# The key norm of an RWKV-7 layer: sums in eight columns, root on GpSimd, spread by products with the identity

## The diff under test

The squared keys become the stationary operand, in four blocks of 128 tokens, against two columns of the head matrix: the sums now lie with the tokens on the partitions, in eight columns (four blocks, two heads). VectorE clamps these, GpSimd raises them to the power -0.5 in place. A new job "kb" on bank 7 multiplies each column, broadcast over 64 columns, with the identity, which puts the inverse norm of every token under each of its head's features. VectorE then scales the keys by their gain and by this product in one instruction that reads PSUM. The wait of keys_by_values on bank 7 is now for "kb".

```diff
-        FILL = [("wa", 0), ("k",), ("kn",), ("r",), ("wa", 1)]
+        FILL = [("wa", 0), ("k",), ("kn",), ("r",), ("kb",), ("wa", 1)]
...
-        PREP_BANK = {"r": 6, "k": 6, "kn": 7, "w0": 6, "a0": 7, "w1": 7, "a1": 6}
+        PREP_BANK = {"r": 6, "k": 6, "kn": 7, "kb": 7, "w0": 6, "a0": 7, "w1": 7, "a1": 6}
...
                 b = open_job(pe, jb, ("kn", u))
                 pe.wait_ge(ksq_ready, u + 1)
-                nc.tensor.matmul(b[:, :], head_ones, kraw, start=True, stop=True).then_inc(full[jb[("kn", u)][0]], 1)
+                for m in range(NT):
+                    last = nc.tensor.matmul(b[:, 2 * m:2 * m + 2], kraw[:, m * P:(m + 1) * P], head_ones[:, ::HEAD], start=True, stop=True)
+                last.then_inc(full[jb[("kn", u)][0]], 1)
+            if piece[0] == "kb":
+
+                b = open_job(pe, jb, ("kb", u))
+                pe.wait_ge(knorm_root, u + 1)
+                for m in range(NT):
+                    for h in range(2):
+                        last = nc.tensor.matmul(b[half[h], m * P:(m + 1) * P], key_rstd[:, 2 * m + h:2 * m + h + 1].to_broadcast([P, HEAD]), ident[:, :],
+                                                start=True, stop=True)
+                last.then_inc(full[jb[("kb", u)][0]], 1)
...
-            if piece[0] == "kkn":
-                act.wait_ge(knorm_clamped, u + 1)
-                nc.scalar.activation(rk_cols, rk_cols, ACT.Sqrt).then_inc(knorm_root, 1)
...
             if piece[0] == "kn":
-                job_read(dve, jb, ("k", u))
-                nc.vector.tensor_scalar(kkn, kT, pc[:, V_KK:V_KK + 1], None, ALU.mult)
                 b = job_full(dve, jb, ("kn", u))
-                nc.vector.tensor_scalar(rk_cols, b[:, :], 1e-24, None, ALU.max).then_inc(knorm_clamped, 1)
+                nc.vector.tensor_scalar(key_rstd, b[:, 0:2 * NT], 1e-24, None, ALU.max).then_inc(knorm_clamped, 1)
                 dve.drain().then_inc(free[jb[("kn", u)][0]], 1)
             if piece[0] == "kkn":
-                dve.wait_ge(knorm_root, u + 1)
-                nc.vector.reciprocal(rk_cols, rk_cols)
-                dve.drain()
-                nc.vector.tensor_tensor(kkn, kkn, rk_cols, ALU.mult)
+                job_read(dve, jb, ("k", u))
+                b = job_full(dve, jb, ("kb", u))
+                nc.vector.scalar_tensor_tensor(kkn, kT, pc[:, V_KK:V_KK + 1], b[:, :], ALU.mult, ALU.mult).then_inc(free[jb[("kb", u)][0]], 1)
                 dve.drain()
...
+        def key_root(pool, n):
+            pool.wait_ge(knorm_clamped, n)
+            nc.gpsimd.tensor_tensor(key_rstd, key_rstd, mhalf[:, 0:2 * NT], ALU.pow).then_inc(knorm_root, 1)
...
-                        job_read(pe, rj, ("kn", u) if more else ("kt1", u))
+                        job_read(pe, rj, ("kb", u) if more else ("kt1", u))
                         keys_by_values(pe, u)
...
                     if lv == 1 and more:
                         for k in range(4, ND):
                             proj_piece(pe, rj, "r", u, k)
+                        prep_pe(pe, ("kb",), rj, u)
...
                     if lv == 1 and more:
-                        prep_act(act, ("kkn",), rj, u)
                         prep_act(act, ("r",), rj, u)
-
-                        nc.scalar.activation(table, mhalf[:, 0:1], ACT.Tanh)
...
                     if lv == 1 and u:
                         y_rstd(pool, u)
+                    if lv == 3 and u < NPAIR - 1:
+                        key_root(pool, u + 1)
```

More of the change, by code:

```diff
@@ L192, in trunk @@
         rstd16 = tiny(16)
+        key_rstd = tiny(2 * NT)
         mhalf = tiny(16)
@@ L484, in levels_dve @@
                 dve.drain()
-        FILL = [("wa", 0), ("k",), ("kn",), ("r",), ("wa", 1)]
+        FILL = [("wa", 0), ("k",), ("kn",), ("r",), ("kb",), ("wa", 1)]
         LAST = LEVELS - 1
-        PREP_BANK = {"r": 6, "k": 6, "kn": 7, "w0": 6, "a0": 7, "w1": 7, "a1": 6}
+        PREP_BANK = {"r": 6, "k": 6, "kn": 7, "kb": 7, "w0": 6, "a0": 7, "w1": 7, "a1": 6}
         def prep_jobs(piece, u):
-            names = {"r": ["r"], "k": ["k"], "kn": ["kn"]}.get(piece[0])
+            names = {"r": ["r"], "k": ["k"], "kn": ["kn"], "kb": ["kb"]}.get(piece[0])
             if piece[0] == "wa":
@@ L508, in trunk @@
             more = u < NPAIR - 1
-            for piece in FILL[:4] if more else []:
+            for piece in FILL[:5] if more else []:
                 order += prep_jobs(piece, u)
             order += [(("x0", u), 6)] + ([(("yT", u), 7)] if u else [])
-            order += prep_jobs(FILL[4], u) if more else []
+            order += prep_jobs(FILL[5], u) if more else []
             for lv in range(LEVELS):
@@ L528, in trunk @@
             order += [("cols", 4)] if t == 1 else []
-        order += [("w", 5), ("a", 6), (("w0", 0), 2), (("a0", 0), 3), (("r", 0), 0), (("k", 0), 1), (("v", 0), 4), (("kn", 0), 7),
+        order += [("w", 5), ("a", 6), (("w0", 0), 2), (("a0", 0), 3), (("r", 0), 0), (("k", 0), 1), (("v", 0), 4), (("kn", 0), 7), (("kb", 0), 7),
                   (("w1", 0), 2), (("a1", 0), 3), ("ga", 5), ("gb4", 6), ("gb", 7)]
@@ L707, in start_pe @@
                     prep_pe(pe, ("kn",), pj, 0)
+                if k == 5:
+                    prep_pe(pe, ("kb",), pj, 0)
             prep_pe(pe, ("wa", 1), pj, 0)
@@ L733, in start_act @@
             prep_act(act, ("wa", 0), pj, 0)
-            for piece in (("r",), ("cum", 0), ("k",), ("kkn",)):
+            for piece in (("r",), ("cum", 0), ("k",)):
                 prep_act(act, piece, pj, 0)
@@ L759, in start_pool @@
             pool.drain().then_inc(consts_ready, 1)
+            key_root(pool, 1)
         def start_dve(dve):
```

## The program it belongs to

```python
k = xk @ w_k
...
kk = heads((k * k_k).astype(jnp.float32))
kk = kk / jnp.maximum(jnp.sqrt(jnp.sum(kk * kk, -1, keepdims=True)), 1e-12)
...
for direction in range(2):
    ...
    y = y + wkv7_scan(r_h, decay, k_d, v_h, -kk, kk * a_h, reverse=(direction == 1))
```

## Where the time went without the edit

| what | value |
|---|---|
| time, median of 3 runs | 2031.95 us (2026.77 to 2033.05) |
| the profiled execution's own time | 2029.76 us |
| its span | 2027.7 us |
| TensorE busy | 1821.4 us (90%) |
| VectorE busy | 798.6 us (39%) |
| ScalarE busy | 519.5 us (26%) |
| GpSimd busy | 240.1 us (12%) |
| TensorE busy from 135 to 555 us | 64.7, 66.0, 64.8, 64.9, 63.1 and 64.8 of each 70 us |

### Profiler output for the unedited kernel

How to read it: one execution, slowest core, us unless ns; L and a number is a source line. 1 busy time by engine, 2 the same in 40 slices (tenths; PEclk the granted TensorE clock), 3 DMA queues, 4 the chain that set the end, 5 groups by cost and what they waited for, 6 DMA issues and landing times. The chain is left out here.

```text
span 2027.7 us, 44869 instructions
## 1 busy us (share of the span) xinstructions
PE 1821.4 (90%) x19992; PEld 950.3 (47%) x19992; DVE 798.6 (39%) x1448; ACT 519.5 (26%) x1025; POOL 240.1 (12%) x294
## 2 busy tenths in 40 slices
PE   7889999989996959999898989999895999998987
PEld 4456656656666433333333336666443433333332
DVE  7855755665663241111221122667614112221211
ACT  3344444344343211110101012555411110001010
POOL 2203213303302110000000001111111000000000
PEclk9999999999999979999999999999997999999999
DMA  4101101101112579999999971200037999999997
GB/s 122 35 3 38 44 10 37 44 10 37 43 40 89 199 299 407 427 427 427 428 427 426 427 320 48 80 23 23 1 147 285 394 427 428 428 426 429 426 427 319
DMA packets 85865, 459.98 MB, mean 227 GB/s; under 512 B 16805, under 2 KB 49962, under 8 KB 61354
## 3 DMA queue, kind: packets, MB, share of 16 engines
q1 hardware_dynamic: 83658, 449.78, 54.5%
q0 software_dynamic: 2016, 7.34, 0.9%
HBM read 449.23 MB, written 7.86 MB: 225 GB/s over the span
## 5 line engine op out<-in xcount | busy, mean ns | idle before, releaser
L1676 PE MATMUL banks<-arena 128*64 128x512 f32 x3072 | 685.0, 599 | 51.9 <-DMA arena<-in_moe_w_down 34.5
L1676 PEld LDWEIGHTS banks<-arena 128*64 128x64 f32 x3072 | 222.4, 138 | 478.1 <-issue 435.3
L1779 DVE TENSOR_TENSOR arena<-arena,banks 128x512 f32<-128x512 f32 x128 | 88.0, 687 | 329.8 <-PE banks L1722 329.8
L545 PE MATMUL banks<-arena 128*128 128x512 f32 x384 | 187.1, 613 | 1.3 <-ACT arena L585 1.3
L873 PE MATMUL banks<-arena 64*64 64x64 f32 x7168 | 144.1, 221 | 35.5 <-issue 28.8
L873 PEld LDWEIGHTS banks<-arena 64*64 64x64 f32 x7168 | 131.5, 134 | 78.5 <-issue 60.8
L1225 POOL TENSOR_TENSOR arena<-arena 128x512 f32<-128x512 f32 x80 | 102.6, 1307 | 431.5 <-DVE arena L1282 431.5
L1735 ACT ACTIVATE arena<-banks 128x512 f32<-128x512 f32 x32 | 19.1, 597 | 411.1 <-PE banks L1676 411.1
L1722 PE MATMUL banks<-arena 128*128 128x512 f32 x256 | 113.7, 597 | 3.0 <-ACTq L1744 3.0
L1768 DVE SCALAR_TENSOR_TENSOR arena<-arena,banks 128x512 f32<-128x512 f32 x32 | 33.6, 1050 | 206.8 <-PE banks L1676 206.8
L1379 PE MATMUL banks<-arena 128*128 128x512 f32 x256 | 112.6, 595 | 1.8 <-POOLq L400 1.3
(11 more groups left out here) (299 smaller groups left out, 2193.8 us busy)
## 6 DMA issues: line engine op xcount, KB each, us to landing
arena<-in_moe_w_gate SPq DMA_DIRECT2D x64, 2048.0 KB, 36.0
arena<-in_moe_w_up SPq DMA_DIRECT2D x64, 2048.0 KB, 38.1
arena<-in_moe_w_down SPq DMA_DIRECT2D x58, 2048.0 KB, 39.2
arena<-in_moe_w_down SPq DMA_DIRECT2D x16, 512.0 KB, 21.4
out_dram<-arena SPq DMA_DIRECT2D x12, 512.0 KB, 2.7
arena<-in_x SPq DMA_DIRECT2D x8, 512.0 KB, 6.0
arena<-in_rw_wr SPq DMA_DIRECT2D x8, 512.0 KB, 3.8
arena<-in_rw_wk SPq DMA_DIRECT2D x8, 512.0 KB, 5.5
```

The lines of the kernel that those rows point to most:

```text
L545: last = nc.tensor.matmul(b[:, :], w_sl[:, n, k, :], xmix[n][:, k, :], start=(k == 0), stop=(k == ND - 1))
L1676: last = nc.tensor.matmul(b[z * CAP:(z + 1) * CAP, :], st[:, k, :], ring[g % RING][:, k, z * 512:(z + 1) * 512], start=(c % 2 == 0 and k = ...
L1779: nc.vector.tensor_tensor(xs, xs, b[:, :], ALU.add).then_inc(free[COMB[j]], 1)
```

## Timing with the edit

The edit hardly moved the run time (+0.41%).

The changed kernel takes 2039.09 us (median of 8 runs, 2035.54 to 2045.53) against 2031.67 us (8 runs, 2026.77 to 2036.56) for the kernel before. The two medians are 7.4 us apart. The ratio worked out from all these runs is 1.0041, with a 95% interval of 1.0029 to 1.0054: slower, by 6 to 11 us.

What follows compares the result with a forecast made beforehand. TensorE's fixed order bounds the head pairs, each level by its matmuls or VectorE's eviction of X. Per pair +1.1 +1.9 -1.4 = +1.6, taken as +1.0, seven times, less about 1 us: +6 us, 2038 us, range 2027 to 2046.

Steps and rivals of the forecast that it cites:

- The new wait: At keys_by_values, level 2: bank 7 is read only after both evictions of X, so it begins 1.9 us later.
- The products: On TensorE: eight products of 128 columns with the identity add 1.1 us a pair, all counted, as no gap exists there.
- The sums: Sums of squares on TensorE: one wide product traded for four with new weights, taken as nothing.
- The power on GpSimd: On GpSimd: the power, 2.4 us, hides behind the r projection.
- What came back: TensorE's wait for X of level 3 goes, -1.4 us a pair; part of a later VectorE wait is given back.
- The start: In the start of the kernel, about 1 us is saved.
- The sum: Over the head pairs: +1.0 us seven times, less about 1 us: +6 us, and nothing downstream gives it back.
- The way to the other side: Levels 3 and 4: waits of some 2.7 us a pair go, new wait covered: about 2022 us; faster 0.17.

## Afterwards

### Why the prediction was right

The main cause of the loss is that TensorE reaches keys_by_values, the product of keys by values in level 2, later in every pair: 14.17 us after the sums of squares begin, where it was 11.20 us. 1.80 us of that is a wait for VectorE, about 1.0 us the new products with the identity. With VectorE's read of the spread norm put ahead of its two evictions of X, and nothing else changed, the wait was gone and the kernel took 2029.08 us instead of 2039.09 us.

**The new wait.** The prediction had keys_by_values begin 1.9 us later because its bank 7 is freed only by a read that stands behind two evictions in VectorE's queue. The trace shows 1.80 us in each of seven pairs, 12.6 us in all. The scaled product that frees the bank was put at 0.75 us and took 0.74 us. Its terms, 343.11 + 1.29 + 0.75, add up to 345.15 and not to the "some 345.3" that it wrote, so to 1.75 us, which is nearer still. Right.

**The products.** Eight products of half the array's width were put at 1.1 us a pair by the row of the quarter-size ones. They take 1.02 us between their start and that of the next product. With three quarters of them left out, each pair was shorter by 0.66 us and the kernel took 2033.36 us, 5.7 us less. Per instruction of 128 columns that is 0.66 / 12 = 0.055 us; an instruction of the r projection, 512 columns over the full width, takes 3.60 / 8 = 0.45 us, or 0.11 us for 128 columns. Half the time for the same columns is what two halves of the array give if they work at once. The Trainium skill, TensorEngine Tiling (Array Packing), section Key Properties, states that different tiles can load weights and multiply in parallel; the trace agrees with 0.055 against 0.11 us.

**The sums.** The prediction took nothing for trading one wide product of the sums for four. Four products with new weights and two columns each took 0.91 us up to the next product (332.59 to 333.50), the wide one 0.96 us (332.20 to 333.16). Nothing was to be gained there, as the prediction took it.

**The power on GpSimd.** It was said to hide behind the r projection. It runs from 334.30 to 335.94 us, its 1.64 us being less than the 2.4 us of the row used, and the products that need it start at 342.77. Hidden, with almost 7 us to spare.

**What came back.** The prediction gave 1.4 us a pair for the wait on X of level 3, and 0.6 us for a later wait. Behind keys_by_values the seven pairs did become 10.5 us shorter (116.4 to 105.9 us), 1.5 us a pair, less than the 2.0 us allowed. But the composition was another one, and that the term came near was luck. The waits of the level products for X fell from 5.8 us over all pairs to 0.9 us, 0.7 us for each of the seven pairs and not 1.4: the pair from which the prediction read had one of the longest, and in some pairs there was none. Most of the rest are waits of TensorE for its own instructions, of which the prediction knew nothing: 28.8 us before, 18.8 us after. They show as gaps without a named cause, all at the same place of a block of 256 instructions, and every one of them ends 1.2 to 1.6 us after a transfer of 16,384 bytes of instructions. They are fewer where TensorE is made to wait at keys_by_values (18.8 us, and 18.5 us with three quarters of the products left out) and stay high where it is not (28.8 us before, 25.6 us with the read put ahead, 27.5 us with root and reciprocal left out of the kernel before). So the new wait seems to use up some time that would otherwise be lost a little later, as instructions go on arriving while TensorE stands. Each of these figures comes from one profiled execution, and no run was made to change the instructions alone. Taking the wait of 12.6 us out gained 10.0 us in the medians, which would fit, but their scatter is as large as the difference.

The Trainium skill, Runtime: NRT & Kernel Launch, section Instruction fetch mechanics, has the sequencer fetch instructions in blocks of 16 KiB, 256 instructions, while it executes those before, and calls the cost of crossing a block mostly hidden. The traces agree on the block, and in the level products the crossings were not hidden: 28.8 us before and 18.8 us after.

**The start.** About 1 us was to be saved there. The first pair's bonus product began at 87.14 us instead of 87.30 in the two profiled executions, but at 89.59 us in that of the kernel with the read put ahead, whose start is the same. The scatter is larger than the term, so no run shows the 1 us.

**The sum.** +2.97 us a pair up to keys_by_values makes 20.6 us over seven pairs, 10.5 us came back behind it, and 2.1 us in the rest of the pairs: +8.0 us in the two profiles, +7.4 us in the medians, where +6 was forecast. The spans of the two profiles differ by 8.8 us, so nothing downstream absorbed it.

**The way to the other side.** The prediction said that the kernel is faster if the relieved VectorE takes away its waits in full and the new wait is covered. With root and reciprocal left out of the kernel before, and neither products nor wait added, it took 2017.85 us, 13.7 us less: the relief alone is worth nearly twice the loss. The condition that failed in the change as made is the covered wait. With the read moved ahead, which covers it, the kernel took 2029.08 us, 2.5 us under the one before and barely clear of noise, and not the 2022 us of that rival: the products still cost their time, and the waits for X were 5.8 us over all pairs, where the rival had 2.7 us in each.

What stays open is how much of the time could be won by fewer instructions, and by how much a wait of TensorE really pays for itself in later ones: no run here shows either.

### What to carry to other kernels

A PSUM bank that is handed from job to job can turn a late reader into a wait of TensorE, here 1.80 us a pair: when a job is added to a bank, ask where the read that frees it stands in the reader's queue, and put it ahead of what that queue does next if the engine is idle there anyway. Work moved from VectorE to TensorE is paid in full when TensorE's order has no gap at that place; what the relief gives back has to be read from the waits that VectorE really caused. Read those over all repetitions of the stage and not from one: here one pair showed 1.38 us, and all eight had 5.8 us together. Where TensorE runs hundreds of small products, look at the instruction transfers among the DMA records before a gap without a named cause is put down to another engine.

### What was not expected of the hardware

In all five traces every gap that the waits view calls "issue" in the level products, 111 together, ends 1.2 to 1.6 us after a transfer of 16,384 bytes of instructions, and falls at the same place of a block of 256 instructions: a stream of small products ran out of instructions there. With a forced wait of TensorE of 1.8 us a pair these gaps were 18.8 us over the pairs, without it 25.6 us (the changed kernel, and the same with the read put ahead). GpSimd's power over 128x8 elements took 1.64 us here, against 2.41 us for the same shape and operation in the normalisation of y (mean of the groups); the trace does not say why, and nothing was run on it.
